# Neighbourhood attention by pairs of heads on halves of the TensorE array, with outputs by feature

## The chip, the cores and the metric

The kernel runs on the 8 cores of one Trainium2 chip. Each core works on half of the sequence of one of the four samples (4096 of 8192 latent tokens, all heads). The metric is the device time of the slowest core in microseconds. Engines are named as in the profile: PE is TensorE's matrix multiplication and PEld its weight loads, DVE is VectorE, ACT is ScalarE, POOL is GpSimd, SP is SyncE, which here only issues DMAs.

## The reference, cut to what matters

The layer is a modulated norm, one input projection, two parallel branches (a bidirectional mLSTM and neighbourhood attention), a gated merge of the two, and a SwiGLU feed-forward part. The change touches the attention branch and the merge that reads it. The grid has rows of 64 tokens; a query sees a window of 8 rows by 16 columns with a bias per offset, and all 256 context keys, in one softmax. There are 16 heads of 64 features.

```python
bias = jnp.where(mask_x, bias.reshape(nh, nbc, nq, nk).astype(jnp.float32), -jnp.inf)
s_win = jnp.einsum('byqhd,bykhd->bhyqk', q_x, kb).astype(jnp.float32) + bias[None]
s_ctx = jnp.einsum('byqhd,bchd->bhyqc', q_x, kc).astype(jnp.float32)
p = jax.nn.softmax(jnp.concatenate([s_win, s_ctx], axis=-1), axis=-1)
return (jnp.einsum('bhyqk,bykhd->byqhd', p[..., :nk].astype(v.dtype), vb)
        + jnp.einsum('bhyqc,bchd->byqhd', p[..., nk:].astype(vc.dtype), vc))
...
return (g_a * (ha @ w_a) + g_b * (na_out @ w_b)) @ w_o
```

## The kernel before

The program runs its stages one after another with a barrier between them: projection, gates, mLSTM scan, neighbourhood attention (`stage_natten`, L975), merge (`stage_merge`), feed-forward. In each stage every engine has its own instruction list, written out by hand; semaphores tie them together.

**Attention.** A core has 64 grid rows, worked on as 8 row blocks (`rb`) of 8 rows; 16 heads per block make 128 rounds. A round `n` is one head of one block: 512 queries in four column blocks (`cb`) of 128. Keys lie by feature in `KT` and `KcT` (window and context), queries in `QT`; an even head lies on partitions 0 to 63, an odd one on 64 to 127. The keys of a column block come in chunks (`CHUNKS`): two of 128 keys against all 128 queries, two against 64 queries each. PE writes the window scores, keys on partitions, to `pS` (L1095) and the context scores to `pC` (L1100). DVE adds bias and mask `BM` into `Sb` (L1174, L1176, L1178); POOL made `BM` (L1026). ACT takes the exponential of `pC` into `Pc` (L1150) and of `Sb` into `Pm` (L1154). PE then multiplies the probabilities as weights with values of 65 columns, the 65th being ones, into `pO` (L1117, L1120, L1123), which so holds 64 features and the softmax's sum per query. DVE takes the reciprocal of the sums, 4 per partition (L1185), and multiplies (L1191) into `NAo`, tokens on partitions, which SP stores.

PE's order is `scores(n)`, for an odd head the turn of a pair's queries and keys of the next block (`turn_pair`, L1078), then `values(n - 2)`. `values(n)` waits for `normalise(n - 1)`, as there is one `pO`. DVE's order is `add(n)`, `normalise(n - 3)`, and the copies out of the turned tile (L1160, L1163).

**Merge.** 8 groups of 512 tokens. Per group PE makes 16 banks `m` (L1511) and between them turns the group's four attention tiles `NAt` (L1488), which DVE copies into `naT` (L1636); 16 banks `y` from `haT` and `naT` (L1522, L1529); the next group's gate banks `o` (L1498); and 8 banks `z` (L1539).

## Time and profile before

| | |
|---|---|
| median of 3 runs | 4153.57 us (4108.57 to 4281.32) |
| the profiled execution | 4115.07 us, its slowest core's span 4113.5 us |
| spans of the 8 cores | 4088.6 to 4113.5 us |
| attention stage in that span, from its first scores to its last store | 1644 to 2297 us |
| merge | 2297 to about 3161 us |

The page names each group by its line in the kernel, its engine and operation, and what it writes and reads. Busy time of PE includes the time a matmul needs to run through the array, so matmuls that follow one another overlap, and their pace is the distance of their starts, not their length. The granted clock is a share of TensorE's full clock: 1.00 is 2.4 GHz, 0.50 is 1.2 GHz.

### The profile page before, as it was taken

How to read it: one execution, taken by the hardware profiler on the slowest of the kernel's cores; microseconds unless marked ns; L12 is line 12 of the kernel's file. 1: busy time of each engine (PE TensorE's matmuls, PEld its weight loads, DVE VectorE, ACT ScalarE, POOL GpSimd, SP SyncE). 2: the span in 40 equal slices, each digit the busy share in tenths (PEclk: the TensorE clock that was granted, in tenths of full speed). 3: DMA queues.
4: the chain of work that ended last, by engine and by line, in shares of the span. 5: the costliest groups of instructions: out<-in, count | busy, mean ns of one | idle time of the engine just before them, and what ended most of it. 6: DMA issues, size and time to landing. Idle time of an engine off the chain costs nothing. (4 is left out here: it accounts for less than half of the span.)

```text
span 4113.5 us, 65298 instructions; the slowest of 8 cores (4088.6 to 4113.5 us)
## 1 busy us (share of the span) xinstructions
PE 3379.6 (82%) x21196; PEld 1803.7 (44%) x21196; DVE 1777.6 (43%) x4021; ACT 1213.1 (29%) x2270; POOL 1368.4 (33%) x1106
## 2 busy tenths in 40 slices
PE   5978888888545773888887389999994999999999
PEld 5434444444223552555555234444442444444444
DVE  0544554554479884666555124444342111111111
ACT  1533333333113441544444233333330111111110
POOL 3246655665255445300000235555554000000000
PEclk9999999999755555555555589999997999999999
DMA  8733333333663224221120662333324811111110
GB/s 178 171 112 105 105 108 110 110 105 105 199 188 111 72 72 124 83 71 53 64 79 16 128 129 98 106 107 101 103 92 101 145 42 52 52 52 52 52 42 31
DMA packets 211367, 393.10 MB, mean 96 GB/s; under 512 B 19160, under 2 KB 91864, under 8 KB 210912
## 3 DMA queue, kind: packets, MB, share of 16 engines
q1 hardware_dynamic: 179040, 346.32, 26.1%
q0 software_dynamic: 32000, 42.60, 7.2%
q8 instruction: 183, 3.00, 0.3%
q14 instruction: 144, 1.18, 0.1%
HBM read 295.99 MB, written 135.47 MB: 105 GB/s over the span
## 5 line engine op out<-in xcount | busy, mean ns | idle before, releaser
L276 PE MATMUL pP<-WA,hxT 128*128 128x512 bf16 (+1 forms) x4032 | 820.9, 362 | 119.4 <-DVE hxT L336 118.5
L276 PEld LDWEIGHTS pP<-WA,hxT 128*128 128x128 bf16 x4032 | 364.9, 100 | 543.8 <-issue 162.5
L1737 POOL TENSOR_TENSOR xo<-xo,z 128x512 f32<-128x512 f32 x64 | 80.9, 1264 | 867.7 <-DVE z L1819 867.7
L1776 PE MATMUL pG<-hx2T,Wg 128*128 128x512 bf16 x1408 | 334.8, 381 | 38.1 <-DMA Wu<-w_u 38.1
L1813 DVE TENSOR_TENSOR actT<-pU,sgl 128x512 bf16<-128x512 f32 x176 | 121.8, 692 | 528.0 <-PE pU L1781 488.9
L1801 ACT ACTIVATE sgl<-pG 128x512 f32<-128x512 f32 x176 | 105.2, 598 | 777.0 <-PE pG L1776 777.0
L1781 PE MATMUL pU<-hx2T,Wu 128*128 128x512 bf16 x1408 | 334.0, 380 | 0.0
L1792 PE MATMUL pO<-Wd,actT 128*128 128x512 bf16 x1408 | 307.3, 381 | 4.5 <-DMA Wd<-w_d 4.5
L426 POOL TENSOR_TENSOR st<-st,mhalf 128x8 f32<-128x8 f32 x136 | 223.0, 1640 | 143.8 <-DVE st L384 143.8
L1154 ACT ACTIVATE Pm<-Sb 128x1536 bf16<-128x1536 f32 (+1 forms) x128 | 186.5, 1457 | 222.4 <-PE pO L1123 222.4
L1511 PE MATMUL pM<-hxT,W 128*128 128x512 bf16 x1024 | 233.5, 381 | 0.0
L1776 PEld LDWEIGHTS pG<-hx2T,Wg 128*128 128x128 bf16 x1408 | 138.0, 98 | 205.5 <-issue 40.6
L388 DVE TENSOR_TENSOR tmpn<-pP,st 128x512 f32<-128x512 f32 x136 | 94.1, 692 | 279.1 <-POOL st L426 279.1
L1792 PEld LDWEIGHTS pO<-Wd,actT 128*128 128x128 bf16 x1408 | 138.4, 98 | 172.3 <-issue 7.7
L1781 PEld LDWEIGHTS pU<-hx2T,Wu 128*128 128x128 bf16 x1408 | 138.2, 98 | 167.9 <-issue 3.0
L1319 POOL DMA_DIRECT2D W<-w_in x2 | 1.8, 915 | 589.0 <-POOLq L48 589.0
L1095 PE MATMUL pS<-QT,KT 64*128 64x128 bf16 (+1 forms) x1984 | 183.2, 275 | 1.6 <-DVE KT L1202 1.6
L750 POOL TENSOR_TENSOR Vr<-Vown,TAB 128x1032 bf16<-128x1032 bf16 x64 | 121.9, 1926 | 173.5 <-PE pOs L819 170.8
L1117 PE MATMUL pO<-Vt,Pm 128*128 128x65 bf16 x1024 | 76.5, 240 | 117.2 <-ACT Pc L1150 109.9
L324 ACT ACTIVATE sq<-pP 128x512 f32<-128x512 f32 x136 | 80.6, 593 | 307.7 <-PE pP L276 307.7
L1174 DVE TENSOR_TENSOR Sb<-pS,BM 128x384 f32<-128x384 f32 (+1 forms) x128 | 70.4, 550 | 232.5 <-PE pS L1095 232.5
L1095 PEld LDWEIGHTS pS<-QT,KT 64*128 64x128 bf16 x1984 | 162.1, 135 | 14.0 <-issue 2.7
(201 smaller groups left out, 5711.4 us busy)
## 6 DMA issues: line engine op xcount, KB each, us to landing
xt<-x SPq DMA_DIRECT2D x96, 512.0 KB, 5.5
wm<-w_mod SPq DMA_DIRECT2D x12, 2048.0 KB, 22.7
Vt<-VB SPq DMA_DIRECT2D x68, 260.0 KB
VA<-VAo SPq DMA_DIRECT2D x66, 258.0 KB, 3.5
HS<-H SPq DMA_DIRECT2D x32, 512.0 KB, 3.4
Ht<-HS SPq DMA_DIRECT2D x32, 512.0 KB, 3.7
XN<-xt SPq DMA_DIRECT2D x32, 512.0 KB, 2.9
xo<-XN SPq DMA_DIRECT2D x32, 512.0 KB
```

Of the source, the lines that this page charges most:

```text
L276: mm = pe.matmul(pP[n % 6][:, 0:w], lhsT=hxT[:, sl, kc, :], rhs=g.WA[:, kc, c0:c0 + w], start=(kc == 0), stop=(kc == 7))
L388: ve.tensor_tensor(out=tmpn[:, s2, :].rearrange("p (h d) -> p h d", h=8), in0=pt[:].rearrange("p (h d) -> p h d", h=8), in1=st8[:, s2, 2, ...
L426: po.tensor_tensor(out=st8[:, s2, 2, :], in0=st8[:, s2, 1, :], in1=g.mhalf[:, 0:1].to_broadcast([128, 8]), op=ALU.pow).then_inc(s_rstd, 1)
L750: po.tensor_tensor(out=Vr[:, 2 * (k % 2) + d], in0=Vown[:, T - 2], in1=g.TAB[:, d, :, T:T + 1].to_broadcast([128, 8, 129]), op=ALU.mult).t ...
L1095: mm = pe.matmul(pS[:, cb, c0:c0 + 16 * (i1 - i0)], lhsT=KT[pr, hp, cb, r0:r0 + 4, :].rearrange("p r c -> p (r c)"), rhs=QT[pr, hp, cb, i0 ...
L1154: ac.activation(out=Pm[:, n % 2, :, 0:width(rb)], in_=Sb[:, n % 2, :, 0:width(rb)], func=AF.Exp).then_inc(s_pm, 1)
L1511: mm = pe.matmul(b[:], lhsT=W5[:, kc, 1024 + n * 128:1024 + (n + 1) * 128], rhs=hxT[:, :, kc, :], start=(kc == 0), stop=(kc == 7))
L1776: mm = pe.matmul(pG[q % 3][:], lhsT=Wg[:, kc, m * 128:(m + 1) * 128], rhs=hx2T[:, i % 2, :, kc, :], start=(kc == 0), stop=(kc == 7))
L1781: mm = pe.matmul(pU[q % 3][:], lhsT=Wu[:, kc, m * 128:(m + 1) * 128], rhs=hx2T[:, i % 2, :, kc, :], start=(kc == 0), stop=(kc == 7))
L1792: mm = pe.matmul(pO[q % 2][:], lhsT=actT[:, m, s_ * 128:(s_ + 1) * 128], rhs=Wd[:, m, h * 512:(h + 1) * 512], start=(m == 0), stop=(m == N ...
L1801: ac.activation(out=sgl[:, q % 3, :], in_=pG[q % 3][:], func=AF.Silu).then_inc(s_sil, 1)
L1813: ve.tensor_tensor(out=actT[:, m, :], in0=pU[q % 3][:], in1=sgl[:, q % 3, :], op=ALU.mult).then_inc(s_act, 1)
```

## The change

A round becomes a pair of heads of one row block (`p`, 64 of them), cut into six units (`q`): two of context keys, then four of column blocks. The head of the pair is `e`.

- Scores: for each chunk two matmuls, head 0 on rows 0 to 63 of the array, head 1 on rows 64 to 127, into the two banks of a slot `pR` (three slots, which the turns use as well).
- Bias and mask: PE adds them into the slot, as a matmul of `BM` with the identity as weights. DVE's additions and `Sb` are gone.
- ACT takes one exponential per unit, out of the slot into `Pr` (four slots).
- Values: the values are now the weights (64 columns of the array for each head) and the probabilities stream. Features come out on partitions: `pN` holds 64 features of head 0 above 64 of head 1 by 512 queries. The softmax's sums come from a second set of matmuls with ones as weights, into `pD`, each sum on 64 partitions. There is one `pN` and one `pD`.
- DVE normalises once per pair: a reciprocal of `pD`, 512 elements per partition, and one product into `NAo`, which SP stores at once to `NAT`, laid out by feature.
- The value tiles lose their column of ones. At the start PE waits for the context keys alone.
- Merge: `naT` is loaded from `NAT` as it is, one DMA of 1 MB per group, where there were four loads, four turns and four copies. The load waits for the last `y` bank of the group before and stands behind the loads of `Ht`.

```diff
-    NR, NI = 8, 8 * 16
+    NR, NP = 8, 64
+    units = [(p, q) for p in range(NP) for q in range(6)]
+    NU = len(units)
...
-        Vt = sb("Vt", [128, 6, 4, 16, 65], BF16)
-        NAo = sb("NAo", [128, 2, 4, 1024], BF16)
...
-        pS = ps.enter_context(nc.psum_tensor("pS", [128, 4, 512], F32))
-        pC = ps.enter_context(nc.psum_tensor("pC", [128, 2, 512], F32))
-        pO = ps.enter_context(nc.psum_tensor("pO", [128, 512], F32))
-        pT = ps.enter_context(nc.psum_tensor("pT", [128, 8, 128], BF16))
+        Vt = sb("Vt", [128, 6, 4, 1024], BF16)
+        Pr = sb("Pr", [128, 4, 2, 512], BF16)
+        rc = sb("rcn", [128, 512])
+        NAo = sb("NAo", [128, 2, 512], BF16)
...
+            pT = [pt.enter_context(nc.psum_tensor("pTn%d" % i, [128, 16, 128], BF16)) for i in range(3)]
+        pR = [ps.enter_context(nc.psum_tensor("pRn%d" % i, [128, 2, 512], F32)) for i in range(3)]
+        pN, pD = ps.enter_context(nc.psum_tensor("pNn", [128, 512], F32)), ps.enter_context(nc.psum_tensor("pDn", [128, 512], F32))
...
+        uses = [('turn', n) for n in range(12)]
+        for u, (p, q) in enumerate(units):
+            uses.append(('unit', u))
+            if q == 5 and p // 8 + 1 < NR:
+                uses.append(('turn', turn_no(p // 8 + 1, p % 8)))
+        use_no = {x: i for i, x in enumerate(uses)}
...
-                        sp.wait_ge(s_no, 16 * rb)
-                        for cb in range(4):
-                            sp.dma_start(out=g.NA[8 * rb - 8:8 * rb, 16 * cb:16 * cb + 16, :], in_=NAo[:, (rb - 1) % 2, cb, :]).then_inc(s_nst[(rb - 1) % 2], 16)
...
+                    for hp in range(8):
+                        p = 8 * rb + hp
+                        sp.wait_ge(s_no, p + 1)
+                        sp.dma_start(out=g.NAT[rb, hp], in_=NAo[:, p % 2, :]).then_inc(s_nst[p % 2], 16)
+                        if hp % 4 == 3 and rb + 2 < NR:
+                            load_qk(rb + 2, hp // 4)
...
+                def free_slot(kind, n):
+                    i = use_no[(kind, n)]
+                    if i >= 3:
+                        k, m = uses[i - 3]
+                        if k == 'turn':
+                            pe.wait_ge(s_tc, m + 1)
+                        else:
+                            pe.wait_ge(s_e, m + 1)
+                    return i % 3
...
-                def scores(n):
-                    rb, h, hp, pr = at(n)
-                    pe.wait_ge(s_tc, turn_no(rb, hp) + 1 if rb else 12)
-                    if n == 0:
-                        pe.wait_ge(s_pad, 2)
-                    for cb in range(4):
-                        if n >= 1:
-                            pe.wait_ge(s_add, 3 * (n - 1) + ADDS[cb])
+                def scores(u):
+                    s = free_slot('unit', u)
+                    if q < 2:
+                        for e in range(2):
+                            mm = pe.matmul(pR[s][:, e, :], lhsT=KcT[half(e), q, hp, :], rhs=QT[half(e), hp].rearrange("p b r c -> p (b r c)"), start=True, stop=True)
+                    else:
+                        cb, w = q - 2, width(rb)
                         for c, i0, i1, c0 in CHUNKS[0:4 if rb else 3]:
                             r0 = (8 * rb + 4 * c) % 16
-                            mm = pe.matmul(pS[:, cb, c0:c0 + 16 * (i1 - i0)], lhsT=KT[pr, hp, cb, r0:r0 + 4, :].rearrange("p r c -> p (r c)"), rhs=QT[pr, hp, cb, i0:i1, :].rearrange("p r c -> p (r c)"), start=True, stop=True)
-                    if n >= 1:
-                        pe.wait_ge(s_pc, n)
-                    for j in range(2):
-                        mm = pe.matmul(pC[:, j, :], lhsT=KcT[pr, j, hp, :], rhs=QT[pr, hp].rearrange("p b r c -> p (b r c)"), start=True, stop=True)
-                    mm.then_inc(s_x, 1)
...
-                        pe.wait_ge(s_no, n)
-                    pe.wait_ge(s_pc, n + 1)
-                    pe.wait_ge(s_pm, n + 1)
-                    for cb in range(4):
-                        for c, i0, i1, c0 in CHUNKS[0:2]:
-                            pe.matmul(out4[:, cb, :], lhsT=Pm[:, n % 2, cb, c0:c0 + 128], rhs=Vt[:, rg(c), cb, h, :], start=(cb == 0 and c == 1), stop=False)
-                    for cb in range(4):
-                        for c, i0, i1, c0 in CHUNKS[2:4 if rb else 3]:
-                            pe.matmul(out4[16 * i0:16 * i1, cb, :], lhsT=Pm[:, n % 2, cb, c0:c0 + 64], rhs=Vt[:, rg(c), cb, h, :], start=False, stop=False)
-                    for cb in range(4):
-                        for j in range(2):
-                            mm = pe.matmul(out4[:, cb, :], lhsT=Pc[:, n % 3, j, cb * 128:(cb + 1) * 128], rhs=VcA[:, j, h, :], start=False, stop=(cb == 3 and j == 1))
+                            for e in range(2):
+                                pe.matmul(pR[s][:, e, c0:c0 + 16 * (i1 - i0)], lhsT=KT[half(e), hp, cb, r0:r0 + 4, :].rearrange("p r c -> p (r c)"),
+                                          rhs=QT[half(e), hp, cb, i0:i1, :].rearrange("p r c -> p (r c)"), start=(c == 1), stop=False)
+                        if p < 16 and q == 2:
+                            pe.wait_ge(s_bm, 2 * p + 2)
+                        for e in range(2):
+                            mm = pe.matmul(pR[s][:, e, 0:w], lhsT=g.identb[:], rhs=BM[:, 2 * hp + e, (0, 1, 1, 2)[cb], 0:w], start=False, stop=True)
+                    mm.then_inc(s_f, 1)
...
+                def values(u):
+                    pe.wait_ge(s_e, u + 1)
+                    if q == 0 and p >= 1:
+                        pe.wait_ge(s_no, p)
...
+                    head = lambda e: slice((2 * hp + e) * 64, (2 * hp + e) * 64 + 64)
+                    if q < 2:
+                        for e in range(2):
+                            pe.matmul(pN[half(e), :], lhsT=Vc[:, q, head(e)], rhs=Pr[:, u % 4, e, :], start=(q == 0), stop=False)
+                        for e in range(2):
+                            mm = pe.matmul(pD[half(e), :], lhsT=g.onesb[:, 0:64], rhs=Pr[:, u % 4, e, :], start=(q == 0), stop=False)
+                    else:
+                        cb = q - 2
+                        chunks = CHUNKS[0:4 if rb else 3]
+                        for c, i0, i1, c0 in chunks:
+                            for e in range(2):
+                                pe.matmul(pN[half(e), 128 * cb + 16 * i0:128 * cb + 16 * i1], lhsT=Vt[:, (2 * rb - 1 + c) % 6, cb, head(e)], rhs=Pr[:, u % 4, e, c0:c0 + 16 * (i1 - i0)],
+                                          start=False, stop=(q == 5 and c == chunks[-1][0]))
+                        for c, i0, i1, c0 in chunks:
+                            for e in range(2):
+                                mm = pe.matmul(pD[half(e), 128 * cb + 16 * i0:128 * cb + 16 * i1], lhsT=g.onesb[:, 0:64], rhs=Pr[:, u % 4, e, c0:c0 + 16 * (i1 - i0)],
+                                               start=False, stop=(q == 5 and c == chunks[-1][0]))
                     mm.then_inc(s_pv, 1)
...
-                pe.wait_ge(s_ctx, 64)
+                pe.wait_ge(s_ctx, 32)
...
-                for n in range(NI + 2):
-                    if n < NI:
-                        rb, h, hp, pr = at(n)
-                        scores(n)
-                        if h % 2 == 1 and rb + 1 < NR:
-                            turn_pair(turn_no(rb + 1, hp), rb + 1, hp)
-                    if n >= 2:
-                        values(n - 2)
+                for u in range(NU + 2):
+                    if u < NU:
+                        p, q = units[u]
+                        scores(u)
+                        if q == 5 and p // 8 + 1 < NR:
+                            turn_pair(turn_no(p // 8 + 1, p % 8), p // 8 + 1, p % 8)
+                    if u >= 2:
+                        values(u - 2)
...
-                    ac.wait_ge(s_x, n + 1)
-                    if n >= 3:
-                        ac.wait_ge(s_pv, n - 2)
-                    ac.activation(out=Pc[:, n % 3], in_=pC[:], func=AF.Exp).then_inc(s_pc, 1)
-                    ac.wait_ge(s_add, 3 * (n + 1))
-                    if n >= 2:
-                        ac.wait_ge(s_pv, n - 1)
-                    ac.activation(out=Pm[:, n % 2, :, 0:width(rb)], in_=Sb[:, n % 2, :, 0:width(rb)], func=AF.Exp).then_inc(s_pm, 1)
+                for u, (p, q) in enumerate(units):
+                    s, w = use_no[('unit', u)] % 3, 512 if q < 2 else width(p // 8)
+                    ac.wait_ge(s_f, u + 1)
+                    if u >= 4:
+                        ac.wait_ge(s_pv, u - 3)
+                    ac.activation(out=Pr[:, u % 4, :, 0:w], in_=pR[s][:, :, 0:w], func=AF.Exp).then_inc(s_e, 1)
...
-                    ve.wait_ge(s_s, 4 * n + 1)
-                    ve.tensor_tensor(out=Sb[:, n % 2, 0, 0:w], in0=pS[:, 0, 0:w], in1=BM[:, h, 0, 0:w], op=ALU.add).then_inc(s_add, 1)
-                    ve.wait_ge(s_s, 4 * n + 3)
-                    ve.tensor_tensor(out=Sb[:, n % 2, 1:3, 0:w], in0=pS[:, 1:3, 0:w], in1=BM[:, h, 1, 0:w].unsqueeze(1).to_broadcast([128, 2, w]), op=ALU.add).then_inc(s_add, 1)
-                    ve.wait_ge(s_s, 4 * n + 4)
-                    ve.tensor_tensor(out=Sb[:, n % 2, 3, 0:w], in0=pS[:, 3, 0:w], in1=BM[:, h, 2, 0:w], op=ALU.add).then_inc(s_add, 1)
-                def normalise(n):
-                    ve.wait_ge(s_pv, n + 1)
-                    ve.reciprocal(out=rc[:, n % 2, :], in_=out4[:, :, 64]).then_inc(s_rc, 1)
-                    ve.tensor_tensor(out=NAo[:, rb % 2, :, h * 64:(h + 1) * 64], in0=out4[:, :, 0:64], in1=rc[:, n % 2, :].unsqueeze(2).to_broadcast([128, 4, 64]), op=ALU.mult).then_inc(s_no, 1)
+                def normalise(p):
+                    ve.wait_ge(s_pv, 6 * (p + 1))
+                    if p >= 1:
+                        ve.wait_ge(s_no, p)
+                    ve.reciprocal(out=rc[:], in_=pD[:]).then_inc(s_rc, 1)
+                    ve.wait_ge(s_rc, p + 1)
+                    if p >= 2:
+                        ve.wait_ge(s_nst[p % 2], 16 * (p // 2))
+                    ve.tensor_tensor(out=NAo[:, p % 2].rearrange("p (r b c) -> p b r c", r=8, b=4), in0=pN[:].rearrange("p (b r c) -> p b r c", b=4, r=8),
+                                     in1=rc[:].rearrange("p (b r c) -> p b r c", b=4, r=8), op=ALU.mult).then_inc(s_no, 1)
...
-                def load_na(t):
-                    if t >= 2:
-                        sp.wait_ge(s_tr, turn_done('na', t - 2))
-                    sp.dma_start(out=NAt[:, t % 2, :], in_=NAf[t * 128:(t + 1) * 128, :]).then_inc(s_nal[t % 2], 16)
+                def load_na(i):
+                    if i >= 1:
+                        sp.wait_ge(s_mm, done('y', i - 1, 15))
+                    sp.dma_start(out=naT[:], in_=g.NAT[i].rearrange("d p t -> p d t")).then_inc(s_nal, 16)
...
-                        load_na(4 * i + 4)
-                        load_na(4 * i + 5)
                         load_h(4 * i + 6)
                         load_h(4 * i + 7)
+                        load_na(i + 1)
...
-                        if n in (1, 4, 7, 10):
-                            turn_tile('na', 4 * i + n // 3)
...
-                            pe.wait_ge(s_naT, pt + 1)
                         else:
...
-                def copy_na(t):
-                    i, s = t // 4, t % 4
-                    ve.wait_ge(s_tr, turn_done('na', t))
-                    if i >= 1 and s == 0:
-                        ve.wait_ge(s_mm, done('y', i - 1, 15))
-                    ve.tensor_copy(out=naT[:, :, s * 128:(s + 1) * 128], in_=turn_bank('na', t)[:]).then_inc(s_naT, 1)
```

PE in the second row block, before: the end of one head's round and the next one. `pS` and `pC` are scores, `pT` the turned tile, `pO` the outputs.

```order
L1100 MATMUL pC<-QT,KcT 128x512 x2
L1078 MATMUL pT<-identb,TQK 128x128 x8
L1117 MATMUL pO<-Vt,Pm 128x65 x8
L1120 MATMUL pO<-Vt,Pm 64x65 x8
L1123 MATMUL pO<-VcA,Pc 128x65 x8
L1095 MATMUL pS<-QT,KT 128x128 x2
L1095 MATMUL pS<-QT,KT 128x64 x2
```

PE at the same place now, from the last values of one pair (the first four rows) to the first values of the next (`pNn` and `pDn` are `pN` and `pD`, `pRn` is `pR`, `pTn` the turned tile).

```order
L1145 MATMUL pNn<-Pr,Vt 64x128 x4
L1145 MATMUL pNn<-Pr,Vt 64x64 x4
L1149 MATMUL pDn<-Pr,onesb 64x128 x4
L1149 MATMUL pDn<-Pr,onesb 64x64 x4
L1113 MATMUL pRn<-QT,KT 128x128 x4
L1113 MATMUL pRn<-QT,KT 128x64 x4
L1118 MATMUL pRn<-BM,identb 128x384 x2
L1137 MATMUL pNn<-Pr,Vc 64x512 x2
L1139 MATMUL pDn<-Pr,onesb 64x512 x2
```

Between the last values of a pair and the first of the next stand the scores of one unit; before, a whole head's scores, and for an odd head a turn, stood between the values of two heads.

DVE in the second row block, before: one head without a copy of a turned tile.

```order
L1174 TENSOR_TENSOR Sb<-pS,BM 128x384
L1176 TENSOR_TENSOR Sb<-pS,BM 128x768
L1178 TENSOR_TENSOR Sb<-pS,BM 128x384
L1185 RECIPROCAL rc<-pO 128x4
L1191 TENSOR_TENSOR NAo<-pO,rc 128x4x64
```

DVE at the same place now: all that it does for a pair of heads.

```order
L1185 COPY QT<-pTn 128x8x4x16
L1188 COPY KT<-pTn 128x8x24
L1188 COPY KT<-pTn 128x256 x2
L1188 COPY KT<-pTn 128x8x24
L1195 RECIPROCAL rcn<-pDn 128x512
L1199 TENSOR_TENSOR NAo<-pNn,rcn 128x4x8x16
```

The three additions are gone, and one reciprocal of 512 elements per partition stands where there were two of 4.

## Rows read from the trace of the kernel before

**Rows 1.** Cores: span and mean granted clock of the slowest core.

```profile
core 7: 4113.5 us, clock 0.820
```

**Rows 2.** Windows: length, busy us (x count) per engine, granted clock, DMA share, GB/s.

```profile
1644.00:2297.00 653.00, 531.32 (x5696) 376.34 (x5696) 379.17 (x920) 318.80 (x257) 37.72 (x16) 0.50 0.17 58
2380.00:2390.00 10.00, 10.00 (x60) 5.02 (x59) 1.38 (x2) 3.04 (x6) 0.00 (x0) 1.00 1.17 178
2560.00:2568.00 8.00, 7.29 (x32) 3.41 (x33) 4.89 (x7) 4.30 (x7) 7.09 (x7) 0.74 0.34 133
```

**Rows 3.** Timeline, neighbourhood attention, one head: start, length, engine, line, idle before.

```profile
1905.30 1.46 PE L1095 MATMUL pS<-QT,KT 64*128 64x128 bf16 x16
1906.57 1.04 PE L1100 MATMUL pC<-QT,KcT 64*128 64x512 bf16 x2
1907.54 1.03 PE L1078 MATMUL pT<-identb,TQK 128*128 128x128 bf16 x8
1907.76 1.02 ACT L1150 ACTIVATE Pc<-pC 128x1024 bf16<-128x1024 f32 x1 [0.81 <-PE pC L1100]
1907.88 0.17 DVE L1185 RECIPROCAL rc<-pO 128x4 f32<-128x4 f32 x1
1908.16 0.42 DVE L1191 TENSOR_TENSOR NAo<-pO,rc 128x256 bf16<-128x256 f32 x1
1908.94 0.60 PE L1117 MATMUL pO<-Vt,Pm 128*128 128x65 bf16 x8 [0.36 <-ACT Pc L1150]
1909.47 0.43 PE L1120 MATMUL pO<-Vt,Pm 128*64 128x65 bf16 x8
1909.83 0.62 PE L1123 MATMUL pO<-VcA,Pc 128*128 128x65 bf16 x8
1910.39 0.28 PE L1095 MATMUL pS<-QT,KT 64*128 64x128 bf16 x1
```

**Rows 4.** Groups of lines, 1739 to 2222 us: count, busy, mean ns, idle before.

```profile
L1154 ACT ACTIVATE Pm<-Sb 128x1536 bf16<-128x1536 f32 x94 | 139.5, 1484 | 168.9 <-PE pO L1123 168.9
L1100 PE MATMUL pC<-QT,KcT 64*128 64x512 bf16 x188 | 97.6, 622 | 0.0
L1150 ACT ACTIVATE Pc<-pC 128x1024 bf16<-128x1024 f32 x95 | 97.4, 1025 | 77.1 <-PE pC L1100 77.1
L1117 PE MATMUL pO<-Vt,Pm 128*128 128x65 bf16 x760 | 56.8, 240 | 84.8 <-ACT Pc L1150 81.4 <-DVE NAo L1191 3.4
L1078 PE MATMUL pT<-identb,TQK 128*128 128x128 bf16 x368 | 47.6, 311 | 0.0
```

**Rows 5.** Groups by form, whole span: the same columns.

```profile
L936 DVE RECIPROCAL dn<-dn 128x6 f32<-128x6 f32 x64 | 12.2, 191 | 6.9 <-DVE dn L934 0.5
L936 DVE RECIPROCAL dn<-dn 128x4 f32<-128x4 f32 x32 | 5.7, 179 | 3.6 <-DVE dn L934 0.5
L1185 DVE RECIPROCAL rc<-pO 128x4 f32<-128x4 f32 x128 | 22.2, 174 | 6.1 <-PE pO L1123 6.1
L1819 DVE TENSOR_TENSOR z<-pO,g2B 128x512 f32<-128x512 f32 x64 | 44.3, 692 | 266.4 <-PE pO L1792 266.4
```

**Rows 6.** Timeline, mLSTM scan: array halves in turn, by columns, then by rows.

```profile
1564.21 0.65 PE L796 MATMUL pPs<-Vr,Kown 128*64 128x129 bf16 x8
...
1572.68 0.29 PE L819 MATMUL pOs<-Cs,kqT 64*128 64x129 bf16 x2
```

**Rows 7.** Timeline, start of the attention stage.

```profile
1607.80 26.54 SPq L1040 DMA_DIRECT2D Vt<-VB  x12
...
1615.57 1.01 PE L1078 MATMUL pT<-identb,NAo 128*128 128x128 bf16 x8 [35.30 <-DMA VcA<-VCB]
...
1643.99 1.22 PE L1095 MATMUL pS<-QT,KT 64*128 64x128 bf16 x12 [1.64 <-DVE KT L1202]
```

**Rows 8.** Timeline, merge: the turn of one attention tile.

```profile
2585.85 0.61 PE L1488 MATMUL pT<-identb,NAt 128*128 128x128 bf16 x8
2586.29 3.62 PE L1511 MATMUL pM<-hxT,W 128*128 128x512 bf16 x16
```

More of the change, by code:

```diff
@@ L1193, in vec_prog @@
                 for j in range(2):
                     ve.wait_ge(s_tr, j + 1)
-                    ve.tensor_copy(out=KcT[:, j], in_=pT[:]).then_inc(s_tc, 1)
+                    ve.tensor_copy(out=KcT[:, j], in_=slot(j)[:, 0:8, :]).then_inc(s_tc, 1)
                 for hp in range(8):
@@ L1203, in vec_prog @@
                     c.then_inc(s_tc, 1)
-                for n in range(NI + 3):
-                    if n < NI:
-                        add(n)
-                    if n >= 3:
-                        normalise(n - 3)
-                    if n < NI:
-                        rb, h, hp, pr = at(n)
-                        if h % 2 == 1 and rb + 1 < NR:
-                            copy_pair(turn_no(rb + 1, hp), hp, (8 * (rb + 2)) % 16)
+                for p in range(NP):
+                    rb, hp = p // 8, p % 8
+                    if rb + 1 < NR:
+                        copy_pair(turn_no(rb + 1, hp), hp, (8 * (rb + 2)) % 16)
+                    normalise(p)
         sm.close()
@@ L1663, in vec_prog @@
                 for i in range(NGRP):
-                    for s in range(4):
-                        copy_na(4 * i + s)
-                        if i >= 1:
+                    if i >= 1:
+                        for s in range(4):
                             copy_hx2(4 * (i - 1) + s)
```

130 lines of the change are left out of this document (47 added, 83 removed).

## Prediction, made before the changed kernel was run

> **What bounds the kernel now.** First the cores: they differ by 0.6%, and the sum below is made for core 7, the slowest, with 4113.5 us [rows 1]. The profiled execution took 4115.07 us, 1.6 us more than that span; the median of the three runs shown is 4153.57, 38 us above it, and the lowest is 4108.57. I add differences to 4115.
>
> Then the windows by stage. Attention takes 653 us from its first scores to its last store. PE is busy for 531 of them, no other engine for more than 379, and the granted clock is 0.50, 1.2 GHz, throughout [rows 2]. Projection, scan and feed-forward are not touched.
>
> Then one head in the timeline, 5.09 us from scores to scores [rows 3]. PE starts 16 score matmuls in 1.27 us (0.079 each), the context scores 0.42 us apart (1.04 for two, less one of 0.62 [rows 4]), turns in (1.03 − 0.31) / 7 = 0.103 us each. Then it waits until 1908.94. The profile names ACT, but in PE's program `values(n - 2)` also waits for `normalise(n - 3)`, whose product ends at 1908.58, 0.36 us ahead. In 483 us PE waits 84.8 us ahead of L1117, 0.9 us a head [rows 4]. So the stage is a loop of PE work (about four fifths) and a wait at the hand-over of the output bank. A pair of heads takes 653 / 64 = 10.2 us.
>
> **PE's work for a pair, at 1.2 GHz.** Whether halves of the array run side by side decides most of it, and the scan shows both kinds. Two matmuls on row halves with 129 columns each last 0.29 us together, so one takes no more than that. Eight such on column halves take 0.65 in all: less 0.3 for the last pair, three steps of 0.12 between four pairs, which is about one matmul's 129 / 1200 = 0.107 us and not two [rows 6]. So I price a pair of half-array matmuls as one.
>
> From [rows 3], for full width (384 keys' columns per column block):
> - context scores: 2 units × 0.42 = 0.84 us
> - window scores: 4 units × 4 steps, 16 × 0.08 = 1.3
> - bias and mask: 8 matmuls of 384 columns on the full array, which no row has; 0.42 × 384 / 512 = 0.315 each, 2.5
> - context values: 2 units × 2 steps (`pN`, `pD`) × 0.42 = 1.7
> - window values: 4 units × 8 steps × 0.08 = 2.6
> - turn: 8 × 0.103 = 0.8
> - changes of the array's form. From L1117's last start (1908.94 + 0.60 − 0.24 = 1909.30) to L1120 it is 0.17 us, and from L1120 to L1123 and on to L1095 it is 0.18 [rows 3, 4], where 65 columns need 0.05. A change costs 0.12, less some 0.02 since the next matmul follows faster. Before there were four a head. Now a column-block unit goes rows, full, columns (three) and a context unit rows, columns (two): 4 × 3 + 2 × 2 = 16 a pair, 1.6 us.
>
> Sum 11.3 us. Before, by the same rows, PE's work was about 8.2 us a pair and the waits 2. The work grows: sums that were a 65th column now stream a second time, and PE does what DVE did. Bounds: with no charge for changes 9.7, with half-array matmuls one after another 11.3 + 6.4 = 17.7.
>
> **The hand-over.** There is one `pN` and one `pD`. `values` of the next pair's first unit waits for `normalise` of this pair, and only one unit's scores stand between. DVE must do:
> - a reciprocal of 512 elements per partition. No row has one so wide. The one of 6 elements takes 191 ns, the one of 4 takes 179, and L1185's takes 174 [rows 5]. That is 6 ns an element, where a product of 512 takes 692 ns, not over 1.35. The lower bound is a product's 0.69 us; by the slope it is 0.15 + 512 × 0.006 = 3.2 us. I take 3.2, since it is the only slope of this operation that the trace has.
> - the product, 0.69 (L1819's form).
> - hand-overs: the last matmul's way through the array 0.2 (0.31 less its 0.107 of columns), PE to the next engine 0.15 (1907.61 to 1907.76), DVE to itself 0.11 (1908.05 to 1908.16), DVE to PE 0.36 [rows 3].
>
> Sum 4.7 us, of which PE fills 0.33 + 0.63 + 0.2 = 1.2 with scores of the unit in between. PE then stands for 3.5 us, queued behind it all further scores, and so ACT. ACT needs 2 × 1.03 + 4 × 0.80 = 5.3 us a pair (0.80 for 768 elements, from 1025 and 1484 ns for 1024 and 1536 [rows 4]), so it is not the bound. DVE's copies of the turned tile come ahead of the reciprocal, while PE still works on the pair. The stores, 8 of 128 KB a block where there were 4 larger ones, wait on nothing new: DMA's share is 0.17 [rows 2].
>
> The Trainium skill (VectorE: DVE Perf Modes, First, the fixed hardware budget) says that Reciprocal is an iterative divide with a repeat count of 8. Read as eight cycles of that page's 0.96 GHz for an element it would be an estimate of 4.4 us and 77 us more in the kernel; the row's slope gives 3.2.
>
> **The sum.** A pair takes 11.3 − 1.2 + 4.7 = 14.8 us; 64 take 947. The first block has three chunks (64 columns fewer in 5 streams of 4 units, 1280 / 1200 = 1.1 less in 8 pairs) and the last no turns (8 × 0.8 less): 932. Against 653 that is +279. The start: PE waits 35.3 us for the context values [rows 7] and now only for the keys, and three slots take DVE's wait out of the turns. But the window values land as late as before (their last issue is at 1634.3, and the landing follows), so I take −5 of the 19 that lie there. Merge: 32 turns, from the start of one to the next matmul 0.44 us [rows 8], −14; the copies were not waited for, and the load has 16 banks of time. Total 4115 + 279 − 5 − 14 = 4375. I forecast 4370, since some stretches may be granted the full clock.
>
> **The clock.** PE was granted 1.00 in 10 us without a gap, and 0.74 around a wait in the merge [rows 2]. In attention it never rose, with waits of about a microsecond per head. Now a stretch of 11 us has no wait but 16 changes of form, and then PE stands for 3.5 us, longer than any wait there now. I take it that the clock stays at 0.50 nearly always.
>
> **The rivals.**
> - *The clock is up for half of the work.* For: the stretches without waits. Against: the changes of form and the long wait. It saves half of (11.3 − 1.6) / 2 = 4.9 us a pair: 12.4 us, 777 in all with the corrections, total 4220.
> - *The clock is up always.* PE's work is then 11.3 − 4.9 = 6.4, with shorter changes 6.2 us, the loop 6.2 − 0.7 + 4.7 = 10.2 us, the stage 645, the total 4088: no change. Against: every hand-over leaves PE idle for 4 us.
> - *A reciprocal at a product's price.* Then the hand-over is 2.2 us, PE stands for 1 us, and the clock probably rises: 6.2 − 0.7 + 2.2 = 7.7 us a pair, the stage 485, the total 3930, faster. It decides from a reciprocal under about 1 us. Against: [rows 5]. With such a reciprocal and the clock at 0.50 a pair takes 12.3, the total is 4215.
> - *The reciprocal costs more than its slope.* The slope stands on two elements more; at half as much again, 9 ns, it takes 4.8 us and adds 1.5 a pair: 4470. The Trainium skill (VectorE: DVE Perf Modes, First, the fixed hardware budget) would by the repeat count of 8 give 4450, an estimate that no row here shows.
> - *Halves of the array do not run side by side.* 6.4 us more a pair: 4780. Against: [rows 6].
>
> **How the numbers follow.** The forecast with its clock at 0.50 (4330 to 4430, from the form changes at 0.09 to 0.13 us and the reciprocal at 3.0 to 3.4): 0.53. Clock up for half of it: 0.15. Clock up always: 0.08. Cheap reciprocal and high clock: 0.10. Cheap reciprocal at 0.50: 0.06. Dearer reciprocal 0.04. Halves in series 0.04. The range 4190 to 4450 holds the first, second and fifth, 0.74, and reaches into the sixth. About 2% is what a measurement of this kernel tells from no change. Faster 0.10, within 2% 0.08 (the clock always up), slower 0.82.
>
> **What would show it.** Right: a RECIPROCAL of 128x512 at 3.2 us, 64 of them, and PE idle about 3.5 us ahead of the context values' first matmul, put down to DVE's `NAo`; PE's granted clock 0.50 in the stage; score matmuls of the two heads starting together; gaps of 0.17 to 0.18 at each change of form; a merge 14 us shorter; the stage 932 us long. Wrong: a reciprocal near 0.7 us, or a clock of 1.00 in the stage, would each break the sum; so would ACT or a slot `pR` as what PE waits for.

## The result, and the profile after

The changed kernel is slower: 4273.82 us at the median of four runs (4262.42 to 4452.15) beside 4137.72 before, a ratio of 1.034 with an interval of 1.024 to 1.045. The forecast was 4370, with a range of 4190 to 4450 that holds it. The measured time lies below the forecast's own band of 4330 to 4430; the range holds it because it was drawn round some of the rivals too. The direction and the place were right, the size was not: +151 us between the two profiled executions (4115 to 4266), where the sum said +260. Executions in which the cores of one die (half of the chip's eight) were granted a lower clock than the others are left out in what follows.

The cores (span and mean granted clock), core 7 beside [rows 1], and core 2, the slowest now:

```profile
core 2: 4264.7 us, clock 0.861
core 7: 4246.8 us, clock 0.862
```

The same core is 133 us longer than it was. The mean clock has risen, from 0.820 to 0.862. The window of core 7 from the first scores to the last store (columns as in [rows 2]):

```profile
1605.00:2449.00 844.00, 574.90 (x7680) 293.63 (x7680) 323.51 (x408) 328.37 (x385) 59.83 (x26) 0.76 0.14 49
```

and of core 2, first a middle part, which the runs below are compared in, and then one pair:

```profile
1700.00:2050.00 350.00, 245.78 (x3292) 126.08 (x3292) 140.38 (x189) 138.92 (x163) 14.05 (x6) 0.76 0.14 48
...
1969.44:1982.16 12.72, 8.88 (x124) 4.52 (x125) 5.20 (x7) 5.18 (x6) 0.00 (x0) 0.77 0.07 26
```

This answers to [rows 2]. PE is busy for 575 us, not much more than 531, and is granted 0.76 in place of 0.50, but the stage is far longer: PE stands for 844 − 575 = 269 us, where it was 122. In one pair of 12.72 us PE works 8.88 and stands for 3.84. The groups between 1700 and 2300, core 2 (columns as in [rows 4]), tell at what:

```profile
L1195 DVE RECIPROCAL rcn<-pDn 128x512 f32<-128x512 f32 x46 | 154.5, 3358 | 44.5 <-PE pDn L1149 44.5
...
L1137 PE MATMUL pNn<-Pr,Vc 128*64 128x512 bf16 x186 | 59.2, 627 | 177.5 <-DVE NAo L1199 177.5
...
L1199 DVE TENSOR_TENSOR NAo<-pNn,rcn 128x512 bf16<-128x512 f32 x46 | 31.8, 692 | 8.3 <-DVE rcn L1195 8.3
```

A reciprocal takes 3358 ns, by [rows 5] a slope of (3358 − 191) / 506 = 6.3 ns an element, and PE waits for DVE's `NAo` 177.5 us in 46 pairs, 3.86 each. The timeline at a hand-over, with PE's first matmuls behind it and some of the later ones (core 2):

```profile
1969.44 0.64 PE L1137 MATMUL pNn<-Pr,Vc 128*64 128x512 bf16 x2 [3.84 <-DVE NAo L1199]
...
1970.44 0.50 PE L1113 MATMUL pRn<-QT,KT 64*128 64x128 bf16 x8
1970.87 0.82 PE L1118 MATMUL pRn<-BM,identb 128*128 128x384 bf16 x2
1971.62 0.64 PE L1137 MATMUL pNn<-Pr,Vc 128*64 128x512 bf16 x2
...
1975.49 0.36 PE L1145 MATMUL pNn<-Pr,Vt 128*64 128x128 bf16 x8
1975.69 0.34 PE L1149 MATMUL pDn<-Pr,onesb 128*64 128x128 bf16 x8
...
1977.55 0.34 PE L1113 MATMUL pRn<-QT,KT 64*128 64x128 bf16 x8
1977.80 3.36 DVE L1195 RECIPROCAL rcn<-pDn 128x512 f32<-128x512 f32 x1 [0.97 <-PE pDn L1149]
1977.82 0.50 PE L1118 MATMUL pRn<-BM,identb 128*128 128x384 bf16 x2
1981.33 0.69 DVE L1199 TENSOR_TENSOR NAo<-pNn,rcn 128x512 bf16<-128x512 f32 x1 [0.17 <-DVE rcn L1195]
1982.16 0.64 PE L1137 MATMUL pNn<-Pr,Vc 128*64 128x512 bf16 x2 [3.84 <-DVE NAo L1199]
```

The same group of eight score matmuls starts 0.43 us ahead of its bias at 1970.44 and 0.27 us ahead at 1977.55. The granted clock of the two stretches says why (columns as in [rows 2]):

```profile
1969.44:1973.00 3.56, 3.56 (x26) 1.19 (x26) 0.00 (x0) 0.81 (x1) 0.00 (x0) 0.50 0.25 88
1975.00:1978.00 3.00, 3.00 (x71) 2.20 (x69) 1.35 (x6) 2.30 (x3) 0.00 (x0) 1.00 0.02 5
```

Behind the pause PE works at 1.2 GHz, and later in the pair at 2.4. That is the main difference to the forecast.

The first and the last of the 64 reciprocals of core 7 give the mean pair, (2444.44 − 1637.63) / 63 = 12.8 us:

```profile
1637.63 3.36 DVE L1195 RECIPROCAL rcn<-pDn 128x512 f32<-128x512 f32 x1 [1.96 <-PE pDn L1149]
...
2444.44 3.36 DVE L1195 RECIPROCAL rcn<-pDn 128x512 f32<-128x512 f32 x1 [7.84 <-PE pDn L1149]
```

### The profile page after: what moved, and what is told of

Same layout as the page of the kernel before. It is cut to its first block and busy times, and to the rows that moved or that the text cites. A ratio compares the mean times of both kernels' runs of the same rounds, so it can differ in the third digit from the quotient of the medians.

```text
span 4264.7 us, 67449 instructions; the slowest of 8 cores (4231.2 to 4264.7 us)
## 1 busy us (share of the span) xinstructions
PE 3391.4 (80%) x22755; PEld 1704.1 (40%) x22924; DVE 1699.8 (40%) x3477; ACT 1221.4 (29%) x2398; POOL 1368.6 (32%) x1105
## 5 line engine op out<-in xcount | busy, mean ns | idle before, releaser
L276 PE MATMUL pP<-WA,hxT 128*128 128x512 bf16 (+1 forms) x3943 | 808.4, 360 | 126.6 <-DVE hxT L336 114.0
L1177 ACT ACTIVATE Pr<-pRn 128x768 bf16<-128x768 f32 (+2 forms) x384 | 327.3, 872 | 513.5 <-PE pRn L1118 483.3
L1137 PE MATMUL pNn<-Pr,Vc 128*64 128x512 bf16 x256 | 81.3, 625 | 245.3 <-DVE NAo L1199 243.3
L1195 DVE RECIPROCAL rcn<-pDn 128x512 f32<-128x512 f32 x64 | 214.9, 3358 | 119.6 <-PE pDn L1149 119.6
L1185 DVE COPY QT<-pTn 128x512 bf16<-128x512 bf16 x64 | 27.1, 424 | 409.5 <-PE pTn L1090 409.5
L1118 PE MATMUL pRn<-BM,identb 128*128 128x384 bf16 (+1 forms) x512 | 168.9, 424 | 0.0
```

The costliest lines, as they stand in the source:

```text
L276: mm = pe.matmul(pP[n % 6][:, 0:w], lhsT=hxT[:, sl, kc, :], rhs=g.WA[:, kc, c0:c0 + w], start=(kc == 0), stop=(kc == 7))
L1118: mm = pe.matmul(pR[s][:, e, 0:w], lhsT=g.identb[:], rhs=BM[:, 2 * hp + e, (0, 1, 1, 2)[cb], 0:w], start=False, stop=True)
L1177: ac.activation(out=Pr[:, u % 4, :, 0:w], in_=pR[s][:, :, 0:w], func=AF.Exp).then_inc(s_e, 1)
L1195: ve.reciprocal(out=rc[:], in_=pD[:]).then_inc(s_rc, 1)
```

## The experiments

Theory: the hand-over of the one pair of output banks, with a reciprocal of 512 elements in it, makes the kernel slower. Rivals: PE's own work at a low clock does (its eight bias matmuls, its changes of form, halves that don't run side by side); or the merge or the start. A second question is what the clock answers to, since there the forecast went astray. All times are of the whole kernel; the kernel before took 4108 to 4129 beside them, and 4167 and 4179 in two executions.

**e1: no reciprocal.**

```diff
-                    ve.reciprocal(out=rc[:], in_=pD[:]).then_inc(s_rc, 1)
-                    ve.wait_ge(s_rc, p + 1)
+                    if p == 0:
+                        ve.memset(rc[:], 1.0).then_inc(s_rc, 1)
+                        ve.wait_ge(s_rc, 1)
```

> The changed kernel without its 64 reciprocals: `rcn` is set to 1.0 once and the product alone follows the values (the heads' outputs stay undivided). In the changed kernel's own profile a pair takes 12.72 us: PE busy 8.88, half of it at 1.2 GHz, and idle 3.84 ahead of the context values, of which the reciprocal is 3.36. Theory (the hand-over costs, and its pause is also what takes the full clock away): the idle falls to about 0.5 us, the clock is 1.00 in the stage, PE's work is 6.2 to 6.6 us a pair, a pair takes 7 us, and the total is 4266 - 64 x 5.7 = 3900. Rival (the 16 changes of the array's form hold the clock down, whatever the pause): only the reciprocal goes, 64 x 3.4 = 216 us, the total is 4050 and the granted clock stays about 0.77 in the stage.

Measured: 3976 us in one run, 290 less than 4266. That is 74 more than the reciprocals' 216, so the rival's 4050 is out. The rest goes with a mean clock of the cores of 0.89, for 0.86; that the clock gives it back is inferred here, and e5 and e6 show it. The time is also 76 above what the theory said. The wait that e3 brings to light is in the profile of its other run too, seven times and up to 8.9 us long.

**e2: two reciprocals.**

```diff
-                    ve.reciprocal(out=rc[:], in_=pD[:]).then_inc(s_rc, 1)
-                    ve.wait_ge(s_rc, p + 1)
+                    for k in range(2):
+                        ve.reciprocal(out=rc[:], in_=pD[:]).then_inc(s_rc, 1)
+                        ve.wait_ge(s_rc, 2 * p + k + 1)
```

> The changed kernel with each reciprocal made twice, one after the other. Theory: PE's pause grows from 3.84 to about 7.3 us a pair; 64 x 3.47 = 222 us, total 4490, if the granted clock keeps its 0.77; if the longer pause takes the rest of the full clock away, PE's work goes from 8.88 to about 11.3 us a pair, 155 us more, total 4645. Rival (the pause is not on the path that sets the end): no more than some 20 us above 4266.

Measured: 4491 us (4490.77 and 4491.66), 4266 + 225. The reciprocal lies on the path at its full length. The middle window, core 1:

```profile
1700.00:2050.00 350.00, 189.40 (x2510) 97.35 (x2510) 186.04 (x171) 107.39 (x128) 20.27 (x9) 0.71 0.13 42
```

A pair takes 16.35 us there by the distance of its reciprocals, and PE's work in it is 189.40 / 350 × 16.35 = 8.85 us, as in the changed kernel (8.88). So twice the pause takes no more of the full clock from the work than one pause does.

**e3: the banks copied out before the reciprocal.** This is the whole computation.

```diff
+        dS, nS = sb("dSn", [128, 512]), sb("nSn", [128, 512])
...
-                        pe.wait_ge(s_no, p)
+                        pe.wait_ge(s_ev, 2 * p)
...
-                    ve.reciprocal(out=rc[:], in_=pD[:]).then_inc(s_rc, 1)
+                    ve.tensor_copy(out=dS[:], in_=pD[:]).then_inc(s_ev, 1)
+                    ve.tensor_copy(out=nS[:], in_=pN[:]).then_inc(s_ev, 1)
+                    ve.wait_ge(s_ev, 2 * p + 2)
+                    ve.reciprocal(out=rc[:], in_=dS[:]).then_inc(s_rc, 1)
...
```

The product reads `nS` in place of `pN`.

> The whole computation, with the reciprocal taken off the hand-over: DVE copies `pD` and `pN` to SBUF (about 0.7 us each, from the product's 0.69), PE's next context values wait for these two copies alone, and reciprocal and product read the copies. Theory: PE's pause is 0.2 + 0.15 + 1.4 + 0.36 less the scores in between, about 1.5 us a pair; with the clock at 1.00 a pair takes 6.3 + 1.5 = 7.8 us and the total is 4266 - 64 x 4.9 = 3950. DVE's own work, 3.36 + 0.69 + 1.4 + 1.48 for the turned tile's copies = 6.9 us, is just below that. Rival (form changes hold the clock at 0.77): PE's work stays 8.9, a pair takes 10.4, total 4115. Rival (DVE becomes the bound with its waits on itself): 7.5 to 8 us a pair, PE waits for slots of the turned tile, total 3930 to 3960.

Measured: 3986 us in one run, 280 less than the changed kernel. PE's clock in the middle window is 0.95. Between 3950 and 3986 lies a wait that nobody had named. DVE's waits between 1650 and 2200 in e3, core 6 (total, how often, longest), and PE's from 2050 on:

```profile
DVE dSn L1197 <- PE pDn L1151: 61.1, 57, 2.0
DVE NAo L1204 <- DMA NAT<-NAo: 33.6, 7, 5.9
```

```profile
PE pNn L1139 <- DVE nSn L1198: 12.7, 14, 0.9
PE pRn L1115 <- DVE KT L1190: 4.8, 1, 4.8
```

and the timeline at one of the seven places:

```profile
1795.15 19.20 SPq L1071 DMA_DIRECT2D NAT<-NAo  x4
...
1806.68 0.69 DVE L1204 TENSOR_TENSOR NAo<-nSn,rcn 128x512 bf16<-128x512 f32 x1 [4.83 <-DMA NAT<-NAo]
...
1808.58 0.50 PE L1115 MATMUL pRn<-QT,KT 64*128 64x128 bf16 x8 [3.78 <-DVE KT L1190]
```

Once a block the product waits for a store two pairs back, which stands in SP's queue among the eight loads of the next block's values. DVE's copies of the turned tile stand behind the product, and PE waits for them for a slot. In the changed kernel a pair took 12.8 us and the store had landed by then; DVE waited for no DMA there.

**e4: the copy of `pN` on ACT.**

```diff
+                def copy_out(p):
+                    ac.wait_ge(s_pv, 6 * (p + 1))
+                    if p >= 1:
+                        ac.wait_ge(s_no, p)
+                    ac.activation(out=nS[:], in_=pN[:], func=AF.Copy).then_inc(s_en, 1)
+
                 for u, (p, q) in enumerate(units):
+                    if q == 2 and p >= 1:
+                        copy_out(p - 1)
...
```

DVE keeps the copy of `pD`, and PE waits for both copies.

> As the run before it, with the copy of `pN` on ACT between its exponentials (5.3 us a pair so far) and the copy of `pD` on DVE, side by side. Theory: one copy less in the hand-over, PE's pause is about 0.8 us a pair, a pair takes 7.1 us, total 3910, some 40 us below the version with both copies on DVE. Rival (ACT, with 0.6 us more a pair and in its own order, becomes what PE waits for): a pair takes 7.5 us or more and the total is the same as with both copies on DVE, PE's waits then being put down to ACT.

Measured: 3981 us (3977.64 to 3983.88), ratio to before 0.965 (0.963 to 0.967). The 40 us did not come: it is nearly the same as e3, with the same stores in the way (DVE waits 39.4 us for them, seven times), and PE's pause is now put down to ACT. The rival holds.

**e5: four output buffers.**

```diff
-        NAo = sb("NAo", [128, 2, 512], BF16)
+        NAo = sb("NAo", [128, 4, 512], BF16)
...
-                    if p >= 2:
-                        ve.wait_ge(s_nst[p % 2], 16 * (p // 2))
+                    if p >= 4:
+                        ve.wait_ge(s_nst[p % 4], 16 * (p // 4))
...
```

It starts from e4, and so does e6 from e5.

> The version with the copies on DVE and ACT (e4), and four buffers `NAo` in place of two. In its trace 48 of 63 pairs follow each other in 7.4 to 7.9 us, but at each block one takes 11 to 12.5 and the next 9.2 to 10: DVE's product then waits up to 4.8 us for a store of `NAo` which stands in SP's queue behind the eight loads of the next block's values. Theory: with four buffers the wait goes, 7 blocks x 5.5 us = 38 us, total 3980 - 38 = 3942. Rival (the loads themselves delay something else at that place, such as the turned tile): not over 10 us are gained, 3970.

Measured: 3947 us (three runs within 1.4), ratio 0.959 (0.957 to 0.962). The 34 us are the seven waits, as expected: DVE waits for no store any more. The clock of the middle window is 1.00, with PE's pauses down to 34.9 us in 45 pairs.

**e6: one more unit of scores between the pairs.**

```diff
-                    if u >= 2:
+                    if u >= 2 and not (u < NU and u % 6 == 2 and u > 6):
+                        if u < NU and u % 6 == 3 and u > 6:
+                            values(u - 3)
                         values(u - 2)
```

> As the run before it, and PE's order changed at one place in each pair: the scores of two units, not of one, stand between the last values of a pair and the first of the next. Theory (PE's pause ahead of the context values, 0.9 us in e4, is a dependence that more work covers): the added unit, 0.9 us, fills it; 64 x 0.9 = 57 us, total 3885. Rival (the pause comes back behind it, since the exponentials and the slots of `pRn` then come due later): under 20 us, 3925 to 3940.

Measured: 3908 and 3911 us, ratio 0.950 (0.948 to 0.953). 37 of the 57 us came. A pair takes 6.94 us, and in the middle window of core 7 PE is busy for 346 of 350 us at the full clock:

```profile
1700.00:2050.00 350.00, 346.31 (x6260) 213.28 (x6258) 290.45 (x397) 275.37 (x353) 4.69 (x2) 1.00 0.27 90
```

The hand-over is gone there, and PE's work is the bound. In the first block it isn't. Core 7:

```profile
1684.66 5.13 POOL L1035 TENSOR_TENSOR BM<-Bias,Mk 128x1152 bf16<-128x1152 bf16 x2 [1.93 <-PE pRn L1120]
...
1684.78 2.79 DVE L1216 TENSOR_TENSOR NAo<-nSn,rcn 128x512 bf16<-128x512 f32 x1 [0.24 <-DVE rcn L1211]
...
1688.78 0.32 PE L1115 MATMUL pRn<-QT,KT 64*128 64x128 bf16 x6 [1.96 <-DVE KT L1202]
```

The product, 0.69 us elsewhere, takes 2.79 beside POOL's sums of bias and mask, and PE waits 1.96 us behind it. Four of the seven products that start from 1650 to 1705 are so long.

**e7: no bias matmuls.**

```diff
-                        for e in range(2):
-                            mm = pe.matmul(pR[s][:, e, 0:w], lhsT=g.identb[:], rhs=BM[:, 2 * hp + e, (0, 1, 1, 2)[cb], 0:w], start=False, stop=True)
...
```

PE's wait for `BM` stays, ahead of the scores.

> The changed kernel without its 8 matmuls of bias and mask a pair (the sums lack bias and mask). It prices them, and tells what granted the higher clock. Half of them run at 1.2 GHz and half at 2.4 now, 0.33 and 0.17 us each, 2 us, with the change of form 2.3. Theory (PE's higher clock comes with any stretch of work without a wait, whatever the work): the clock stays near 0.76 and a pair takes 10.4 us, total 4266 - 150 = 4115. Rival (those wide matmuls on the whole array are what the clock rises with): the clock falls to 0.50 as before the change, PE's work is 8.3 us a pair at 1.2 GHz, a pair takes 8.3 + 3.84 = 12.1 us, and the total is 4230.

Measured: 4185 us (4184.25 and 4185.31), 81 less than 4266, and the window's clock is 0.74. So the eight wide bias matmuls on the whole array are not what the higher clock comes with. They are worth 81 / 64 = 1.3 us a pair, so a pair takes 11.5. The window on core 1 tells why it is not the 2.3 expected:

```profile
1700.00:2050.00 350.00, 220.74 (x3438) 134.34 (x3440) 156.16 (x211) 151.91 (x181) 14.04 (x6) 0.74 0.17 58
```

PE is busy for 220.74 / 350 × 11.5 = 7.3 us of a pair, where it was 245.78 / 350 × 12.8 = 9.0, and its pause has grown from 3.8 to 4.3 (133.2 us in 31 waits): two of the eight had filled it.

**e8: one head after the other within a unit.**

```diff
-                        for c, i0, i1, c0 in chunks:
-                            for e in range(2):
+                        for e in range(2):
+                            for c, i0, i1, c0 in chunks:
                                 pe.matmul(pN[half(e), 128 * cb + 16 * i0:128 * cb + 16 * i1], lhsT=Vt[:, (2 * rb - 1 + c) % 6, cb, head(e)], rhs=Pr[:, u % 4, e, c0:c0 + 16 * (i1 - i0)],
...
```

The same at the scores and at `pD`.

> The changed kernel with the window matmuls of one head all ahead of those of the other, so that neighbours in PE's order work on the same half of the array. Theory (halves side by side, as the forecast priced them): the 16 + 32 steps a pair take twice as long; by the steps of 0.08 us at 1.2 GHz and half of it at 2.4 that is 48 x 0.06 = 2.9 us a pair at the present clock, total 4266 + 185 = 4450. Rival (halves never ran side by side, or the order within a unit does not matter): 4266, no change.

Measured: 4277 and 4285 us, some 10 above the changed kernel and not 185. The timeline, core 5:

```profile
1907.78 0.37 PE L1145 MATMUL pNn<-Pr,Vt 128*64 128x128 bf16 x8
...
1907.97 0.37 PE L1149 MATMUL pDn<-Pr,onesb 128*64 128x128 bf16 x8
```

Here four matmuls of the first head come first and then four of the second, and the next group still starts 0.19 us later. Together they stream 2 × 384 = 768 columns, which one after another take 768 / 2400 = 0.32 us even at the full clock. So the halves run side by side all the same: within a unit, the order of the heads does not decide it. The theory of the halves stands, and its account of what the order does to them falls. The last run, e12, measures the halves directly.

**e9: two pauses in each pair of e6.**

```diff
+                    if u < NU and u % 6 in (1, 5):
+                        pe.wait_ge(s_e, u + 1)
```

> The fastest version so far (e6: PE busy for 96% of the middle of the stage, granted clock 0.99, 6.90 us a pair) with two waits put into each pair, at two places some 3 us apart: PE must see the exponentials of the unit that it has just scored. Each pause is the last matmul's way, the exponential (0.8 to 1.0 us) and two hand-overs, about 1.4 us. It imitates the kernel before the change, which waited 0.9 us in each head, and asks why its clock stayed at 0.50. Theory (short pauses that come often hold the clock down): the granted clock in the stage falls to 0.5 or 0.6, PE's work becomes 11 us, a pair takes 14 us, total 3908 + 64 x 7 = 4355. Rival (it was the kind of work, not the pauses): the clock stays above 0.85, a pair takes 6.9 + 2.8 = 9.7 us, total 4090.

Measured: 4123 us in one run. Its middle window on core 4 has pauses (in all 77.5 us in 66 waits, 1.2 us each) and the clock at 0.85:

```profile
1700.00:2050.00 350.00, 272.47 (x4066) 150.91 (x4062) 195.29 (x266) 189.33 (x231) 9.36 (x4) 0.85 0.19 62
```

It is 33 above the rival's 4090 and 230 below the theory's 4355. Short pauses that come often take a part of the clock, not all of it.

**e10: more work in the kernel before.**

```diff
-                    for j in range(2):
+                    for j in (0, 1, 0, 1):
                         mm = pe.matmul(pC[:, j, :], lhsT=KcT[pr, j, hp, :], rhs=QT[pr, hp].rearrange("p b r c -> p (b r c)"), start=True, stop=True)
```

> The kernel before the change with its two context-score matmuls of 512 columns issued twice for each head, with the same result: more wide work in the same pattern of waits. Theory (the kind of work, narrow matmuls of 65 columns, kept the clock of before down): with a larger part of wide work the granted clock rises above 0.50 in attention, and the 0.84 us a head are partly or wholly won back, total below 4200. Rival (the pattern of the waits keeps it down): the clock stays 0.50 and the 128 heads take 0.84 us more each, less what hides in the present wait of 0.9 us; total 4120 + 40 to 107, so 4160 to 4227.

Measured: 4131 to 4150 us, ratio 1.003 (0.998 to 1.008): 128 × 0.84 = 107 us of work for some 11 of time. The theory's total, below 4200, came true without its reason, a higher clock; the rival had the clock right and the time too long. The window on core 7:

```profile
1700.00:2050.00 350.00, 334.09 (x3189) 223.35 (x3190) 203.13 (x497) 167.47 (x134) 4.02 (x2) 0.50 0.19 65
```

PE is busy for 334 of 350 us, 95%, and the clock still is 0.50. In the same window of the kernel before PE waited 57.8 us for ACT in 65 waits and 2.7 us for `NAo`. The added work filled the wait for ACT; what remains is 16.1 us for `NAo`, 0.5 us once a pair. That is far less than the pauses of e9, which leave the clock at 0.85, so pauses alone do not explain why it stays down in the kernel before.

**e11: the merge alone.** The merge of the changed kernel in the kernel before, where `NAT` is a view of `NA`:

```diff
+    g.NAT = g.NA.rearrange("(i r) c f -> i (r c f)", i=8).rearrange("i (d p t) -> i d p t", d=8, p=128)
...
-                            turn_tile('na', 4 * i + n // 3)
```

> The kernel before the change with the merge of the changed one: attention is that of before, and the merge loads its attention output as if it lay by feature, without the 32 turns and their copies (it is read in the wrong order, so the outputs differ). Theory: 32 x 0.44 = 14 us less, the merge is about 835 us from its first matmul to the first of the feed-forward in place of 847, total 4106. Rival (PE waited for something else at these places, as the copies or the norm's tiles): no difference over 4 us.

Measured: ratio 0.994 (0.989 to 0.999). From the merge's first matmul to the feed-forward's, the median over the eight cores is 841 us, before 847, and 835 in the changed kernel. So the turns are worth 6 to 12 us where 14 were expected; the cores differ among themselves by 12 to 16, so this is a rough figure.

**e12: scores on one half of the rows.**

```diff
-                            mm = pe.matmul(pR[s][:, e, :], lhsT=KcT[half(e), q, hp, :], rhs=QT[half(e), hp].rearrange("p b r c -> p (b r c)"), start=True, stop=True)
+                            mm = pe.matmul(pR[s][:, e, :], lhsT=KcT[half(0), q, hp, :], rhs=QT[half(0), hp].rearrange("p b r c -> p (b r c)"), start=True, stop=True)
```

The same at the window scores.

> The fastest version (e6) with the scores of both heads of a pair made on the upper half of the array's rows, from the first head's queries and keys (so the second head's scores are the first's again, and the outputs differ). It takes the side by side away in the scores and nothing else. At the full clock the window scores then take 32 steps and not 16 (0.65 us more a pair, by half of 1.3) and the context scores 0.42 more. Theory (what kept the clock of the kernel before at 0.50 is its scores on one half of the array): the granted clock falls from 0.99 towards 0.50, PE's work becomes 11.3 + 2.1 = 13.4 us a pair, total 3908 + 64 x 6.5 = 4324. Rival (scores on one half do not matter to the clock): it stays at 0.99, a pair takes 6.9 + 1.1 = 8.0 us, total 3976. Second rival (the order of rows already set the pace, and halves gain nothing): 3908, no change.

Measured: 3950 and 3956 us, 43 above e6 and 23 below the rival's 3976. The window on core 0:

```profile
1700.00:2050.00 350.00, 350.00 (x5495) 215.56 (x5493) 262.79 (x354) 251.06 (x313) 7.74 (x4) 1.00 0.26 87
```

and eight window scores with what follows them, first in e12 and then in e6 (core 7):

```profile
1904.61 0.51 PE L1115 MATMUL pRn<-QT,KT 64*128 64x128 bf16 x8
...
1905.05 0.50 PE L1120 MATMUL pRn<-BM,identb 128*128 128x384 bf16 x2
```

```profile
1902.62 0.34 PE L1115 MATMUL pRn<-QT,KT 64*128 64x128 bf16 x8
...
1902.90 0.50 PE L1120 MATMUL pRn<-BM,identb 128*128 128x384 bf16 x2
```

On one half they need 0.44 us to the bias and on both 0.28, 0.16 less: 384 columns at 2.4 GHz. This is the direct measure that halves run side by side. And scores on half of the array don't hold the clock down: it is 1.00.

## Why the prediction was right in direction and off in size

- **The hand-over** was the right mechanism and the larger part. Forecast: PE idle 3.5 us a pair behind a reciprocal of 3.2. Measured: 3.84 and 3.36; e2 puts the reciprocal on the path at its whole length, and e3 to e6 take it off and gain 355 us. By the pair that is 12.8 − 6.9 = 5.9 us, of which 3.9 are the pause and 2.0 the clock behind it (work of 8.9 us for 6.9). The pause is 0.34 longer than forecast: 0.16 more of the reciprocal and 0.4 of cover that was too large (the scores in between run at 2.4 GHz and fill 0.8 us, not 1.2), less 0.2 in the passage from DVE to PE, 0.14 where 0.36 was taken. The 0.36 was misread. In [rows 3] ACT's exponential ends at 1907.76 + 1.02 = 1908.78, later than the product at 1908.58, and the profile names ACT; e10 bears that out. So the wait of the kernel before was mostly for ACT, and not for the output bank, as the prediction has it. The Trainium skill (VectorE: DVE Perf Modes, First, the fixed hardware budget) tells of a repeat count of 8, which I had read as 4.4 us; the trace has 3.36 for 512 elements, and the measurement decides.
- **The clock is the step that failed.** The text took it "that the clock stays at 0.50 nearly always", with changes of form and a pause of 3.5 us as reasons. It was 0.76, and 1.00 in the later part of a pair. PE's work was 12.8 − 3.9 = 8.9 us a pair and not 11.3. With its corrections for the first and last block the forecast had a mean pair of 932 / 64 = 14.6 us, and 12.8 were measured: 63 × 1.75 = 110 us of the error in attention, which is 122 (+274 forecast for start and stage, 279 − 5, and 2448.7 − 2297 = +152 measured); the other 12 lie at the start. The stage was 844 us long where 932 was named. The rival of 12.4 us a pair and 4220 in all, "clock up for half of the work", described what happened and had 0.15. The changes of form do not hold the clock down: they are there at 0.99 and 1.00 (e6). The pause takes a part of it, the first 4 us or so of work behind it, but not all, and twice the pause takes no more (e2). What misled was [rows 2], 0.50 through the whole stage. It belonged to that work, by a property that is still open (below), and I carried it over to other work.
- **PE's work at 1.2 GHz** was priced well: from 1970.44 to 1971.62 a unit of window scores with its bias takes 1.18 us; the terms gave 0.33 + 0.63 + 0.2 = 1.16. At the full clock the terms were too low: e6 needs 6.94 us a pair, and the rivals had 6.2.
- **Halves side by side** held, by e12. **Form changes** cost 0.11 at 1.2 GHz (1971.62 less 1970.87 and 0.64 of columns), as priced.
- **The start** gave more than the 5 us forecast. The first scores came 39 us earlier (1605.2 for 1644.0), and PE then waited 18.2 us for the window values. By the forecast the first scores would have stood at 1639 and the first reciprocal near 1650; it started at 1637.63, some 12 us ahead of that. The scores of five of the first pair's six units and its context values were done before the window values landed, which the prediction left out.
- **The merge**: −6 to −12 for −14, and core 7 gained 8 more in the passage to it (27 us from the last store to its first matmul, before 35), which was not forecast.

Which property of the work before held the clock at 0.50 is not settled. Shown: it was not its pauses alone (e9, e10), nor are scores on half of the rows enough (e12), nor are the bias matmuls on the whole array what lifts it (e7). Its value matmuls of 65 columns on weights of 128 columns are one difference that is left; that was not tried, and there may be others.

## What to carry to other kernels

A bank that is normalised in place should be copied out first, and the reciprocal made from the copy: two copies of 0.69 us free it where the reciprocal and the product took 4.1, and here that turned a loss of 3.4% into a gain of 5% once two more output buffers and a unit of cover were added. Price a reciprocal by its elements in each partition (6.3 ns each here). And price PE's work at both levels of its clock where the form of the work changes; the clock of the old form did not carry over to the new.

## What was not expected of the hardware

- PE at 95% busy with the granted clock at 0.50 in the same window (e10), and at 78% busy with pauses of 1.2 us at 0.85 (e9).
- Matmuls on two halves of the array overlap also when four on one half stand ahead of four on the other (e8).
- DVE's product of two operands in SBUF took 2.79 us in place of 0.69 while POOL was adding (e6, first block). The Trainium skill (SBUF — State Buffer, Who interferes with whom) says that a DVE instruction with two inputs in SBUF contends with a GpSimd instruction that reads SBUF, and that the port pair they share is an exclusive lock. The trace agrees, with 2.79 beside two sums of POOL that took 5.13 us together. In the changed kernel the product always took 0.69; it read one of its operands from the bank `pN`, and POOL's sums of a pair had ended before it began, so that kernel does not test it.
